# Seven half products for the first feed-forward matrix, and an earlier first expert row

## The chip, the cores and the metric

The kernel runs on one core of a Trainium2 chip, in one launch. The metric is the device time of the execution in microseconds; less is better. All data are 32-bit floats. Each `nc.tensor.matmul` of such data appears in the trace as two pairs of a weight load and a matmul record, so the counts of PE records in the rows are twice the counts in the code.

## The reference, cut to what matters

Two stacked networks work on 256 tokens of 1024 features. The first has two layers of a mixer (convolution and gated linear attention), cross attention to a memory, and a SwiGLU feed-forward of width 2816. The second has two layers (latent attention, then a pooling mixer), each closed by a layer of product-key experts: eight heads, sixteen experts for each head and token, each expert a row of 1024 + 1024 floats in a table.

```python
D_FF = 2816
def swiglu(x, w_in, w_out):
    g, u = jnp.split(x @ w_in, 2, axis=-1)
    return (jax.nn.silu(g) * u) @ w_out

def _peer(h, w_q, k1, k2, u_tab, v_tab):
    q = (h @ w_q).reshape(b, l, PEER_HEADS, 2, PEER_HALF)
    s1 = einsum('blhc,hnc->blhn', q[..., 0, :], k1); s2 = einsum('blhc,hnc->blhn', q[..., 1, :], k2)
    v1, i1 = lax.top_k(s1, 16); v2, i2 = lax.top_k(s2, 16)
    # the 16 best of the 256 sums v1 + v2, their expert numbers i1 * 128 + i2, softmax gates g
    a = gelu(einsum('ted,td->te', u_tab[idx], h))
    return einsum('te,ted->td', g * a, v_tab[idx])
```

## The kernel before

Activations lie feature-major, as eight blocks of 128 features by 256 tokens (`x3`). Weights come from one array `panels` of 2 MB panels through a ring of four slots (`weight_ring`). SyncE's queue (`stream`) loads them strictly in the order of a list (`A_PANELS`, then `BC_PANELS`): the load of panel j waits until panel j-4, which lies in the same slot, has been used, and every later load waits behind it. Matmul results go to four PSUM banks in turn (`Ring`, `bank`, `filled`, `full`, `free`); the order of the tiles is written out in `A_TILES` and `BC_TILES`.

**Feed-forward of a layer of the first network.** The first matrix has 11 panels `("fi", i)`, each of four blocks of 1024 x 128: gate, up, gate, up. PE multiplies each block in eight matmuls of 128 x 128 weights with 256 columns of `x3` (`several_tiles` for panel 0, `full_panel` for the others, line 302 and 315). ACT takes the silu of a gate tile (line 909), DVE multiplies it with the up tile into `hid` (line 1109). Between two `fi` panels the list has one panel `("mod", i)` for the second network's modulation vectors: DVE (`modulation`, lines 1066 and 1071) multiplies it with a broadcast vector and sums along the row, in four instructions of 1024 elements, or in eight in the panels whose outputs are needed for the context too (f < 16, that is `mod` 0 to 3; `mod` 1 + i stands beside panel i). Both operands lie in SBUF. So `fi` panels use two of the ring's slots alternately and `mod` panels the other two: panel i + 2 of `fi` can be loaded only when PE has ended panel i. GpSimd has nothing to do there. The second matrix (`fo`, line 806) needs all of `hid` for its first output tile. Before `fi`, a layer norm runs: DVE's lines 472 and 492, ACT's line 502 (`norm_out` counts its blocks).

**Expert layer.** `peer_pe` computes 16 query tiles from panels `pq` (four tiles each) and the scores from panel `pk` (the keys, half a panel). The first two query tiles of the first 128 tokens come first, then head 0's scores. On DVE `first_eight` finds the best eight experts of head 0 (line 1195 to 1213, signal `eight_made`), so that GpSimd can begin to gather; `select` finds the others, head by head (`idx_made`). `peer_pool` (line 1667) issues 512 indirect DMAs in all, 256 for each expert layer: row s brings, for each of 128 tokens, one table row of 8 KB, 1 MB in all, into a buffer. DVE dots the first half with the token (line 1639), ACT makes the weight and a diagonal matrix (lines 1576 to 1590), and PE adds the weighted second half into PSUM (line 1495, signal `row_used`); in `beside`, PE does the remaining query tiles between the rows. `Buffers` hands out the row buffers in turn: eight in the arena ("near"; number 0 lies over the norm's scratch, so the first row waits for `norm_out`, which ACT's line 1736 signals), and halves of the ring's slots ("far") as their panels are done with: two at the start (lent until panel `pq3` is loaded into them, after row 10), two from row 12, two from row 48, two from row 80 and two from row 112. The load of `pq3` (or `pq7` in the second expert layer) thus happens after the gathers have begun.

Of the kernel before, what the change touches and what calls it, by code (L numbers as in the profile page):

```python
# [23 lines left out]
P = 128  # L24
# [34 lines left out]
for i in range(11):  # L59
# [6 lines left out]
            + [("pq", 0), ("pk", 0), ("pq", 1), ("pq", 2), ("pq", 3)])  # L66
C_PANELS = ([("pin", 1), ("pin", 0), ("grp", 0), ("pout", 0), ("pout", 1)]
            + [("pq", 4), ("pk", 1), ("pq", 5), ("pq", 6), ("pq", 7)])
BC_PANELS = B_PANELS + C_PANELS
assert len(B_PANELS) % SLOTS == 0  # L70
# [12 lines left out]
def peer_tiles(l):  # L83
    def stage(name, *numbers, per):
# [22 lines left out]
             ("pin", 0): ("pin", 1), ("pk", 1): ("ps", 15),  # L107
             **{("fo", i): ("fo", min(((i + 1) * FO_CHUNKS - 1) // KF, KD - 1)) for i in range(FO_PANELS)}}
# [32 lines left out]
F_MEM, F_END = columns([("pad", A_SHARE), ("sg", 4 * T), ("hid", KF * T)])  # L141
# [12 lines left out]
LENT = HOME + 2  # L154
JOINS = {"pq1": 12, "pq2": 48, "pq3": 80, "pk": 112}
# [14 lines left out]
class Buffers:  # L170


    def __init__(self, panel_list, l, landed_before=()):
        at = {"pk": panel_list.index(("pk", l)), **{f"pq{i}": panel_list.index(("pq", 4 * l + i)) for i in range(1, 4)}}
        queue = deque(("near", i) for i in range(HOME))
        last, uses = {}, dict(landed_before)
        lent = [("far", 2 * (at["pq3"] % SLOTS) + half) for half in range(2)]
        for place in lent:
            queue.append(place)
            last[place] = "pq0"  # L180
        self.place, self.landed, self.after, self.panel = [], [], [], []
        for s in range(HEADS * TOPK):
            for name, first in JOINS.items():
                if s == first:
                    for half in range(2):
# [4 lines left out]
            if s >= LENT or place not in lent:  # L190
                queue.append(place)
# [23 lines left out]
def build_program(nc, panels, vec_a, vec_b, consts, mask_in, acts, tables, c_rows, out):  # L215
    with ExitStack() as ctx:
# [4 lines left out]

        def sem(name):
            if name not in sems:
                sems[name] = ctx.enter_context(nc.semaphore(name))
# [386 lines left out]
        sg = cut(F_MEM, "sg", "p (f t) -> p f t", f=4)  # L611
# [7 lines left out]
        for layer in range(DEPTH):  # L619
            first = layer == 0  # L620
            head = 1 if first else 0
            with nc.Block() as block:
# [26 lines left out]
                def _(pe):  # L649
# [143 lines left out]
                    e.several_tiles(e.panel("fi", 0), "fi", range(4), KD, x3, T,  # L793
                                 lambda k: pe.wait_ge(sem("norm_out"), 2 * KD + k + 1))
                    for i in range(1, 11):
                        full_panel("fi", i, x3)
                    for i in range(KD):
                        bank = e.bank("fo", i)
                        for k in range(KF):
# [3 lines left out]
                            if i == 0:  # L803
                                rd.read_wait("fi", 2 * k + 1)
# [9 lines left out]
                def _(act):  # L814
# [91 lines left out]
                    for i in range(KF):  # L906
                        if i >= 4:
                            rd.read_wait("fi", 2 * i - 7)
                        ins = nc.scalar.activation(sg[:, i % 4, :], rd.full("fi", 2 * i)[:, 0:T], ACT.Silu)
                        rd.free(ins, "fi", 2 * i)  # L910
# [1352 lines left out]
```

## Time and profile before

| | before |
|---|---|
| median of 3 runs | 2598.45 us (2597.75 to 2601.43) |
| profiled execution, whole | 2601.41 us |
| its span, first to last instruction | 2599.5 us |
| PE busy | 2316.6 us, 89% |
| DVE busy | 1541.7 us, 59% |
| ACT busy | 746.8 us, 29% |
| GpSimd (POOL) busy | 585.8 us, 23% |
| moved by DMA | 777.46 MB, of which 536.90 MB by the gathers |

The span has four kinds of stretches in time: the first network's layers (0 to about 500 and 500 to about 1000 us), in which PE is nearly always busy; the second network's mixers; and the two expert layers' gathers (about 1171 to 1825 and 1923 to 2579 us), in which the DMA engines are full. A timeline row gives start, duration, engine, line, operation, operands and count, and in brackets the idle time before it and what ended that. A row of a window table gives, after the window and its length, busy time and count of PE, PE's weight loads, DVE, ACT and POOL, then the granted clock as a share, the DMA share and GB/s.

### The profile page before, as it was taken

What the parts mean: (1) busy time and instruction counts of PE and PEld (TensorE: products, weight loads), DVE (VectorE), ACT (ScalarE), POOL (GpSimd) and SP (SyncE); (2) the same over time, 40 slices, a digit from 0 to 9 for tenths busy, and PEclk for the clock granted to TensorE, in tenths of its full rate; (3) what the DMA queues carried; (4) which work ended last, traced back from release to release, by engine and by line L of the source; (5) the groups of instructions that cost most, each with busy time, mean ns of one, the idle gap of its engine ahead of it and who ended that gap; (6) DMA issues with size and microseconds to landing.
All of it is one profiled execution on the core that took longest, in us unless ns stands there. A gap on an engine that the chain in (4) does not pass through costs nothing.

```text
span 2599.5 us, 24812 instructions
## 1 busy us (share of the span) xinstructions
PE 2316.6 (89%) x8390; PEld 1510.3 (58%) x8390; DVE 1541.7 (59%) x3761; ACT 746.8 (29%) x2150; POOL 585.8 (23%) x529
## 2 busy tenths in 40 slices
PE   9999999999999999998988778777989987778776
PEld 8678888876888888585543323222765433233222
DVE  4744632265445313456777777776376777677775
ACT  2322100122220003333333333432333333233333
POOL 0000000000000000005444453453024443544442
PEclk9999999999999999999999999999999999999999
DMA  7324586442438853219999999999659999999996
GB/s 301 130 76 184 223 325 261 156 157 98 169 123 315 316 193 137 91 65 394 419 421 420 419 416 414 408 421 420 242 220 421 420 420 420 417 417 416 401 421 277
DMA packets 92750, 777.46 MB, mean 299 GB/s; under 512 B 10320, under 2 KB 11472, under 8 KB 12496
## 3 DMA queue, kind: packets, MB, share of 16 engines
q0 software_dynamic: 73728, 536.90, 50.0%
q1 hardware_dynamic: 18896, 238.99, 24.1%
q8 instruction: 66, 1.08, 0.2%
q14 instruction: 60, 0.49, 0.1%
HBM read 774.80 MB, written 1.05 MB: 298 GB/s over the span
## 4 chain that ended last, share of the span: by engine, by line
DMA 28%; PE 18%; POOL 6%; DVE 5%; issue 3%; ACT 2%; POOLq 0%; ACTq 0%
DMA weight_ring<-tables,arena 17%; DMA arena<-tables,arena 11%; PE misc L1495 7%; POOL arena L1667 4%; PE tile L302 3%; POOL weight_ring L1667 3%; PE tile L315 2%; DVE arena L1639 1%; DVE weight_ring L1639 1%; PE tile L1404 1%; PE tile L1449 1%; PE misc L1835 1%; PE tile L325 1%; ACT arena L1590 0%; PE tile L1812 0%
## 5 line engine op out<-in xcount | busy, mean ns | idle before, releaser
L1495 PE MATMUL misc<-arena 128*128 128x512 f32 x1216 | 583.3, 617 | 145.3 <-ACT arena L1590 145.3
L1667 POOL DMA_INDIRECT arena<-tables,arena x304 | 349.5, 1150 | 802.5 <-DVE arena L1241 408.7
L1639 DVE CUSTOM_DVE_ANT_0 arena<-arena,memT 128x1024 f32<-128x1024 f32 x304 | 371.4, 1224 | 220.8 <-DMA arena<-tables,arena 218.7
L1495 PE MATMUL misc<-weight_ring,arena 128*128 128x512 f32 x832 | 392.4, 610 | 102.8 <-ACT arena L1590 102.4
L1495 PEld LDWEIGHTS misc<-arena 128*128 128x128 f32 x1216 | 225.9, 194 | 437.4 <-ACT arena L1590 228.9
L302 PE MATMUL tile<-xT,weight_ring 128*128 128x256 f32 x1792 | 388.6, 379 | 0.0
L302 PEld LDWEIGHTS tile<-xT,weight_ring 128*128 128x128 f32 x1792 | 340.3, 190 | 47.9 <-issue 1.8
L1495 PEld LDWEIGHTS misc<-weight_ring,arena 128*128 128x128 f32 x832 | 150.7, 191 | 317.5 <-ACT arena L1590 174.9
L1639 DVE CUSTOM_DVE_ANT_0 weight_ring<-weight_ring,memT 128x1024 f32<-128x1024 f32 x208 | 254.2, 1224 | 117.7 <-DMA weight_ring<-tables,arena 116.4
L1576 ACT ACTIVATE arena<-arena 128x2 f32<-128x2 f32 x258 | 52.4, 203 | 803.3 <-DVE arena L1639 803.0
L1667 POOL DMA_INDIRECT weight_ring<-tables,arena x208 | 230.6, 1108 | 112.3 <-issue 53.1
L302 PE MATMUL tile<-arena,weight_ring 128*128 128x256 f32 (+1 forms) x904 | 208.0, 391 | 3.1 <-PEq L570 2.7
L302 PEld LDWEIGHTS tile<-arena,weight_ring 128*128 128x128 f32 x904 | 173.7, 192 | 35.6 <-issue 11.7
L1590 ACT ACTIVATE arena<-cst,arena 128x128 f32<-128x128 f32 x512 | 174.2, 386 | 2.5 <-PE misc L1495 2.4
L806 PE MATMUL tile<-arena,weight_ring 128*128 128x256 f32 x704 | 152.6, 379 | 0.0
L806 PEld LDWEIGHTS tile<-arena,weight_ring 128*128 128x128 f32 x704 | 133.8, 190 | 18.2
L1079 DVE SCALAR_TENSOR_TENSOR xT<-xT,tile 128x256 f32<-128x256 f32 x48 | 20.2, 421 | 189.3 <-PE tile L806 121.1
L1583 ACT ACTIVATE arena<-arena 128x1 f32<-128x1 f32 x512 | 123.3, 287 | 10.5
L1404 PEld LDWEIGHTS tile<-arena,weight_ring 128*128 128x128 f32 x448 | 85.8, 192 | 62.0 <-issue 56.3
L439 ACT ACTIVATE arena<-arena 128x256 f32<-128x256 f32 x72 | 26.8, 417 | 323.9 <-DVE arena L381 323.9
L2116 POOL MEMSET arena<- 128x1024 f32 x1 | 1.0, 951 | 525.4 <-PE tile L302 525.4
L1404 PE MATMUL tile<-arena,weight_ring 128*128 128x256 f32 x448 | 117.3, 382 | 0.0
(292 smaller groups left out, 2376.8 us busy)
## 6 DMA issues: line engine op xcount, KB each, us to landing
weight_ring<-panels SPq DMA_DIRECT2D x109, 2048.0 KB, 8.0
arena<-tables,arena POOLq DMA_INDIRECT x304, 15.1
weight_ring<-tables,arena POOLq DMA_INDIRECT x208, 19.4
arena<-c_rows SPq DMA_DIRECT2D x2, 1024.0 KB, 22.0
weight_ring<-panels SPq DMA_DIRECT2D x1, 1536.0 KB, 10.9
cst<-consts SPq DMA_DIRECT2D x1, 1224.0 KB, 26.2
xT<-acts SPq DMA_DIRECT2D x1, 1024.0 KB, 5.1
memT<-acts SPq DMA_DIRECT2D x2, 512.0 KB, 7.5
```

The costliest lines, as they stand in the source:

```text
L302: ins = nc.tensor.matmul(bank[:, 0:N], w[:, c:c + P], rhs[:, k, 0:N], start=(k == 0), stop=(k == K - 1))
L315: ins = nc.tensor.matmul(banks[j][:, 0:N], w[:, c:c + P], rhs[:, k, 0:N], start=(n == 0), stop=(n == K - 1))
L325: ins = nc.tensor.matmul(bank[:, :], lhs[:, k, j * P:(j + 1) * P], w[:, off + k * width:off + k * width + 512], start=(k == 0), stop=(k == ...
L439: nc.scalar.activation(sq[:, f, :], xc[:, f, :], ACT.Square).then_inc(sem("norm_sq"), 1)
L806: ins = nc.tensor.matmul(bank[:, 0:T], w[:, at:at + P], hid[:, k, :], start=(k == 0), stop=(k == KF - 1))
L1404: ins = nc.tensor.matmul(bank[:, 0:T], w[:, c:c + P], hp[:, k, :], start=(k == 0), stop=(k == KD - 1))
L1495: ins = nc.tensor.matmul(M[2 * a + b][:, :], diag[:, s % NDIAG, :], slot(rows, s)[:, D + b * 512:D + (b + 1) * 512], start=first_row, stop ...
L1576: nc.scalar.activation(gelu[:, c:c + width], dot[:, c:c + width], ACT.Gelu).then_inc(sem("gelu_made"), 1)
L1583: nc.scalar.activation(weight[:, c:c + 1], gelu[:, c:c + 1], ACT.Copy, scale=gate[:, n % 2, k:k + 1]).then_inc(sem("weight_made"), 1)
L1590: nc.scalar.activation(diag[:, s % NDIAG, :], ident, ACT.Copy, scale=weight[:, c:c + 1]).then_inc(sem("diag_made"), 1)
L1639: nc.vector.tensor_tensor_reduce(out=u, in0=u, in1=ht[:, n // PH, :], scale=1.0, scalar=0.0, op0=ALU.mult, op1=ALU.add, accum_out=dot[:, c ...
L1667: pool.indirect_dma_start(slot(rows, s), None, tables, bass.IndirectOffsetOnAxis(idx[:, n % 2, k:k + 1], 0)).then_inc(landing(rows, s), 16)
```

## The change

It has three parts.

1. **Query weights packed ahead of the rows.** The first two query tiles share a panel with the keys (`pk`), the next twelve fill `pq1` to `pq3`, and the last two are half a panel ("tail") that goes to the place of scores not made yet (`last_queries`). There is no panel `pq0`, so every panel of the expert layer is loaded before the gathers begin. Row buffers: near 1 to 7, near 0, then one half slot (that of the first two queries' weights), two more from row 14, two from 32, two from 64 and one from 112.
2. **Best expert's row first.** `first_eight` writes the best expert of head 0 as soon as the two score lists have their maxima (signal `best_made`, two more DVE instructions of 128 x 1); row 0 waits for that, row 1 for `eight_made`. The wait for `norm_out` moves to the row that uses near 0, row 7.
3. **The first feed-forward matrix by seven half products.** Tokens and contraction are cut in half, gate and up blocks form the columns' halves: per panel and per pair of blocks, seven products of 512 x 128 weights with 128 columns take the place of eight. GpSimd makes four sums and differences of weight blocks (128 x 512 each) for each of the 22 pairs of a layer, in place `tsum` (four pairs deep), each waiting for the one before; DVE makes four of `x3` (`xsum`) after the norm, and puts the products together in eight instructions per panel; the silu and the last product take 512 columns at once. PE runs two products that need no sums, then waits for all eight weight sums of its panel.

Parts 1 and 2 as a diff:

```diff
 B_PANELS = ([("zi", 0), ("zi", 1), ("uq", 0), ("uq", 1), ("ukv", 0), ("wo", 0), ("wo", 1)]
-            + [("pq", 0), ("pk", 0), ("pq", 1), ("pq", 2), ("pq", 3)])
+            + [("pk", 0), ("pq", 1), ("pq", 2), ("pq", 3)])
-LENT = HOME + 2
-JOINS = {"pq1": 12, "pq2": 48, "pq3": 80, "pk": 112}
+JOINS = {"pq1": 14, "pq2": 32, "pq3": 64, "pk": 112}
+HALF = PANEL // 2
-        queue = deque(("near", i) for i in range(HOME))
+        queue = deque(("near", i) for i in [*range(1, HOME), 0])
+        queue.append(("far", 2 * (at["pk"] % SLOTS)))
...
             chain(nc.vector.tensor_copy(i16f[:, :, 0:8], i16[:, :, 0:8]))
+            chain(nc.vector.scalar_tensor_tensor(out=idf[:, 0:1], in0=i16f[:, 0, 0:1], scalar=float(NK),
+                                                 in1=i16f[:, 1, 0:1], op0=ALU.mult, op1=ALU.add))
+            nc.vector.tensor_scalar(idx[:, 0, 0:1], idf[:, 0:1], float(l * NEXP), None, ALU.add
+                                    ).then_inc(sem("best_made"), 1)
...
-                if s == 0:
-                    pool.wait_ge(sem("eight_made"), l + 1)
+                if s < 2:
+                    pool.wait_ge(sem("eight_made" if s else "best_made"), l + 1)
...
-                if s == 0:
+                if rows.place[s] == ("near", 0) and rows.after[s] is None:
                     pool.wait_ge(sem("norm_out"), KD * (l + 2))
...
-                    if BC_PANELS[j] in (("pq", 3), ("pq", 7)):
-                        sp.wait_ge(sem("row_used"), HEADS * TOPK * (BC_PANELS[j][1] // 4) + LENT)
+                def tail(j):
+                    if BC_PANELS[j] in (("pq", 3), ("pq", 7)):
...
+                        sp.dma_start(last_queries, panels[NPANELS + l, :, 0:HALF]).then_inc(sem("tail_landed"), 16)
```

Part 3, on PE, GpSimd and DVE:

```diff
-                    for i in range(1, 11):
-                        full_panel("fi", i, x3)
+                    def product(bank, at, block, a, rhs):
+                        for k in range(KD // 2):
+                            ins = nc.tensor.matmul(bank[:, at + a * P:at + (a + 1) * P], block(a)[:, k * P:(k + 1) * P],
+                                                   rhs(k), start=(k == 0), stop=(k == KD // 2 - 1))
+                    for i in range(11):
+                        w = e.panel("fi", i)
...
+                        banks = [e.bank("fi", 4 * i + j) for j in range(2)]
+                        for a in range(2):
+                            product(banks[0], 0, plain(0), a, rows_of(0, first_half))
+                        for a in range(2):
+                            product(banks[1], 0, plain(1), a, rows_of(KD // 2, first_half))
+                        pe.wait_ge(sem("weights_summed"), 4 * (2 * i + 2))
+                        pe.wait_ge(sem("x_summed"), 2)
...
+                    for u in range(KF):
+                        n = A_PANELS.index(("fi", u // 2))
+                        if u == 0:
+                            rd.full("ox", KD - 1)
+                        if u == 2:
+                            rd.full("xo", KD - 1)
+                        if u % 2 == 0:
+                            pool.wait_ge(sem(f"panel_landed{n % SLOTS}"), panels_landed(n, 0 if first else AHEAD))
+                        if u >= 4:
+                            rd.full("fi", 4 * (u // 2 - 2) + 3)
...
+                        nc.gpsimd.tensor_tensor(t1, b12, b11, ALU.subtract).then_inc(sem("weights_summed"), 1)
+                        pool.wait_ge(sem("weights_summed"), 4 * u + 1)
+                        nc.gpsimd.tensor_tensor(t2, b22, t1, ALU.subtract).then_inc(sem("weights_summed"), 1)
...
+                    for i in range(KF // 2):
+                        one = rd.full("fi", 4 * i)
+                        nc.vector.tensor_copy(u4, pairs(one, 0)).then_inc(sem("u_step"), 1)
+                        dve.wait_ge(sem("u_step"), 4 * i + 1)
+                        ins = nc.vector.tensor_tensor(u2, pairs(one, T), u4, ALU.add)
...
+                        modulation(1 + i)
+                        dve.wait_ge(sem("silu_made"), i + 1)
...
+                        nc.vector.tensor_tensor(hid[:, 2 * i:2 * i + 2, :], up[:, :, :], gated[:, :, :], ALU.mult
+                                                ).then_inc(sem("hid_made"), 1)
```

## Rows read from the trace of the kernel before

**Rows 1.** Busy time by stage (window table; its columns are told above).
```profile
281.00:420.00 139.00, 139.00 (x645) 122.36 (x644) 68.27 (x127) 9.52 (x23) 0.00 (x0) 1.00 0.79 302
...
1230.00:1800.00 570.00, 460.86 (x1131) 201.86 (x1130) 419.32 (x1045) 202.47 (x667) 260.56 (x230) 0.99 1.01 418
```

**Rows 2.** Timeline of PE: matmuls of 256 columns, and of 128.
```profile
281.23 64.05 PE L302 MATMUL tile<-xT,weight_ring 128*128 128x256 f32 x296
...
1152.64 3.51 PE L333 MATMUL misc<-ones 128*128 128x128 f32 x30
```

**Rows 3.** Timeline of DVE in the feed-forward: silu product, then a modulation.
```profile
281.50 0.42 DVE L1109 TENSOR_TENSOR arena<-tile,arena 128x256 f32<-128x256 f32 x1 [0.44 <-PE tile L315]
281.84 1.21 DVE L1066 CUSTOM_DVE_ANT_0 arena<-weight_ring,arena 128x1024 f32<-128x1024 f32 x1
...
282.98 1.22 DVE L1071 CUSTOM_DVE_ANT_0 weight_ring<-weight_ring,arena 128x1024 f32<-128x1024 f32 x1
```

**Rows 4.** DMA issues, window 281 to 282: KB, us to landing.
```profile
weight_ring<-panels SPq DMA_DIRECT2D x1, 2048.0 KB, 7.6
```

**Rows 5.** Timeline of POOL at the start: the only passes over data.
```profile
0.74 0.20 POOL L923 MEMSET ones<- 128x128 f32 x1 [0.29 <-POOLq L2257]
...
1.21 0.95 POOL L928 MEMSET arena<- 128x1024 f32 x1
```

**Rows 6.** Timelines of DVE, then POOL, over the first gathered rows.
```profile
1177.36 1.23 DVE L1639 CUSTOM_DVE_ANT_0 arena<-arena,memT 128x1024 f32<-128x1024 f32 x1
...
1180.49 1.23 DVE L1639 CUSTOM_DVE_ANT_0 arena<-arena,memT 128x1024 f32<-128x1024 f32 x1 [1.89 <-DMA arena<-tables,arena]
...
1177.65 1.75 POOL L1667 DMA_INDIRECT arena<-tables,arena  x1 [0.30 <-issue]
1179.71 0.94 POOL L1667 DMA_INDIRECT arena<-tables,arena  x1 [0.30 <-issue]
1180.95 1.58 POOL L1667 DMA_INDIRECT arena<-tables,arena  x1 [0.30 <-issue]
```

**Rows 7.** Timelines of DVE and ACT: the layer norm ahead of the first matrix.
```profile
266.18 1.09 DVE L492 TENSOR_TENSOR arena<-arena 128x256 f32<-128x256 f32 x3
...
271.28 0.60 ACT L502 ACTIVATE xT<-arena,va 128x256 f32<-128x256 f32 x1 [0.19 <-DVE arena L492]
```

**Rows 8.** Timelines of DVE, ACT and POOL: what the first gathers wait for.
```profile
1164.40 0.17 DVE L1197 CAST arena<-arena 128x16 f32<-128x16 uint32 x1
...
1167.83 0.17 DVE L1213 TENSOR_SCALAR arena<-arena 128x8 uint32<-128x8 f32 x1
...
1166.36 4.03 ACT L1736 ACTIVATE xT<-arena,scaled 128x256 f32<-128x256 f32 x8
...
1171.30 1.08 POOL L1667 DMA_INDIRECT arena<-tables,arena  x1 [142.53 <-ACT xT L1736]
1172.68 0.94 POOL L1667 DMA_INDIRECT arena<-tables,arena  x1 [0.31 <-issue]
```

**Rows 9.** Chain that ended last, in order of time: issue and flight of rows.
```profile
1172.68 7.79 DMA arena<-tables,arena
...
1210.95 14.71 DMA arena<-tables,arena
...
1963.18 14.70 DMA arena<-tables,arena
```

**Rows 10.** Timeline of PE over the first rows.
```profile
1182.93 3.42 PE L1495 MATMUL misc<-arena 128*128 128x512 f32 x4 [7.64 <-ACT arena L1590]
...
1187.48 1.88 PE L1495 MATMUL misc<-arena 128*128 128x512 f32 x4
...
1190.50 1.88 PE L1495 MATMUL misc<-arena 128*128 128x512 f32 x4
```

**Rows 11.** DMA issues, windows 1171 to 1172 and 1213 to 1214: KB, us to landing.
```profile
arena<-tables,arena POOLq DMA_INDIRECT x1, 5.9
...
weight_ring<-panels SPq DMA_DIRECT2D x1, 2048.0 KB, 11.8
```

More of the change, by code:

```diff
@@ L174, in __init__ @@
         at = {"pk": panel_list.index(("pk", l)), **{f"pq{i}": panel_list.index(("pq", 4 * l + i)) for i in range(1, 4)}}
-        queue = deque(("near", i) for i in range(HOME))
+        queue = deque(("near", i) for i in [*range(1, HOME), 0])
         last, uses = {}, dict(landed_before)
[L177 to L180, printed above, removed]
+        queue.append(("far", 2 * (at["pk"] % SLOTS)))
+        last[queue[-1]] = "pq0"
         self.place, self.landed, self.after, self.panel = [], [], [], []
@@ L184, in __init__ @@
                 if s == first:
-                    for half in range(2):
+                    for half in ((1,) if name == "pk" else range(2)):
                         place = ("far", 2 * (at[name] % SLOTS) + half)
@@ L189, in __init__ @@
             place = queue.popleft()
-            if s >= LENT or place not in lent:
-                queue.append(place)
+            queue.append(place)
             held = last.get(place)
@@ L905, in _ @@
                     apply_act(act, 2, va, VEC_A, "ln2_g", "ln2_b", head + 1)
[L906 to L910, printed above, removed]
+                    for i in range(KF // 2):
+                        rd.read_wait("fi", 4 * i + 3)
+                        nc.scalar.activation(gated[:, :, :], gated[:, :, :], ACT.Silu).then_inc(sem("silu_made"), 1)
                     if layer == DEPTH - 1:
@@ L1106, in _ @@
                     apply_dve(dve, 2, head + 1)
-                    for i in range(KF):
-                        rd.read_wait("fi", 2 * i)
-                        ins = nc.vector.tensor_tensor(hid[:, i, :], rd.full("fi", 2 * i + 1)[:, 0:T], sg[:, i % 4, :],
-                                                      ALU.mult)
-                        rd.free(ins, "fi", 2 * i + 1)
-                        if i % 2:
-                            modulation(1 + i // 2)
+                    half = KD // 2
@@ L1438, in first_scores @@
                 e.filled(ins, "first", l)
-            w = e.panel("pq", 4 * l)
+            w = e.panel("pk", l)
+            keys = w[:, HALF:]
             for a in range(TT):
@@ L1663, in peer_pool @@
                 elif rows.panel[s]:
-                    rd.full("pq", 16 * l + 4 * int(rows.panel[s][2:]) + 3)
+                    rd.full("pq", 16 * l + 4 * int(rows.panel[s][2:]) + 1)
                 if rows.after[s] is not None:
@@ L2192, in peer @@
         k12 = np.stack([a["peer_k1_2"][l], a["peer_k2_2"][l]], axis=1)
-        wq = four(a["peer_w_q_2"][l])
-        return {"pq": lambda i: wq(i % 4), "pk": lambda i: pad(k12.transpose(3, 0, 1, 2).reshape(P, -1))}
+        wq = lambda first, count: feature_panel(a["peer_w_q_2"][l], [tile(first + j) for j in range(count)])
+        return {"pq": lambda i: wq(4 * (i % 4) - 2, 4), "tail": wq(14, 2),
+                "pk": lambda i: np.concatenate([wq(0, 2)[:, :HALF], k12.transpose(3, 0, 1, 2).reshape(P, -1)], axis=1)}
     made = {
@@ L2209, in lay_out @@
     panels += [made[s](i) for s, i in C_PANELS]
+    panels += [peer(l)["tail"] for l in range(DEPTH)]
     vec_a = np.stack([np.concatenate(
```

138 lines of the change are left out of this document (114 added, 24 removed).

## The prediction

> **What bounds the kernel now.** Read the window table first. In the first network's feed-forward PE is busy for all of the 139 us from 281 to 420, DVE for half of them, the DMA engines for 0.79, and POOL for none [rows 1]. In the gather the DMA engines are full (share 1.01, 418 GB/s) while PE, DVE and POOL all have room [rows 1]. So there are two bounds: PE's stream of matmuls in the 11 `fi` panels of each of two layers, and the DMA engines in each of two gathers. A gathered row is 128 x 8 KB = 1.05 MB; at 420 GB/s that is 2.49 us, and nothing but fewer bytes or an earlier start shortens 256 of them. The timelines come next. PE's shows 296 records of 256 columns in 64.05 us, 0.216 us each, so a panel of 32 matmuls (64 records) takes 13.8 us; panel 0 ends at 281.2 [rows 2]. POOL's shows what the first gathers waited for: row 0 was issued when ACT had made `xT` (line 1736, needed since near 0 lies over the norm's scratch), although DVE had the eight experts already at 1168.0 [rows 8]. The chain that ended last goes through the rows' flights [rows 9], so time won at the head of a gather is won at its end.
>
> **Parts 1 and 2: the gathers.** The two scores' maxima are known when line 1197 ends at 1164.6; two tiny DVE instructions of about 0.2 each put `best_made` at 1165.0. The way from ACT's last signal (1166.36 + 4.03 = 1170.4) to POOL's issue took 0.9 [rows 8], so row 0 goes out at about 1165.8 in place of 1171.3. Row 1 waits for `eight_made`, now 1168.0 + 0.4, so 1169.3 in place of 1172.7: from row 1 on the stream is 3.4 us earlier. An unhindered first row lands 5.9 after its issue [rows 11], so row 1 lands at 1175.2 (before: 1172.68 + 7.79 = 1180.5 [rows 9]). Row 17 landed at 1210.95 + 14.71 = 1225.7 [rows 9], 45.2 after row 1, though 16 rows need 39.9. The other 5.3 are the 2 MB of `pq3`, loaded at 1213 to 1225 in the midst [rows 11] (2.1 MB at 420 GB/s = 5.0), and a short dry spell. With all panels loaded ahead, row 17 lands at 1175.2 + 39.9 = 1215.1, 10.6 earlier.
>
> What then comes late is the row buffers. Nine serve until row 23, so row k waits for PE's use of row k - 9. PE takes 3.01 us a row while it does queries beside (1187.48 to 1190.50 [rows 10]), more than the DMA's 2.49. PE's first row can come only about 1.2 earlier than before, ending near 1184.8, since DVE reaches it after the same selection at 1177.4 (and no longer waits 1.9 for row 1, but does 0.4 more [rows 6]). Row 20 then goes out at 1184.8 + 11 x 3.01 = 1217.9, where 1215.1 + 3 x 2.49 - 5.9 = 1216.7 was wanted: about 1.5 lost. So 9 us per gather. In the second gather row 17 landed at 1963.18 + 14.70 = 1977.9 [rows 9], with the same load in its way; I take 8.5. Together **-17.5 us**, with bounds of -8 (only the two panel loads are saved, or PE's pitch eats the early start) and -22. The panels moved ahead (`pq3`, tail) load on SP's queue while PE does the last tiles and the norm, when the DMA engines stand nearly idle; SP's new wait for the scores has only later panels behind it. Hidden; uncovered, 3 MB would be 7.5 us.
>
> **Part 3, PE alone.** A record of 128 columns took (3.51 - 0.28) / 29 = 0.1116 us [rows 2], slightly over half of 0.216. A panel is 7 x 8 matmuls, 112 records: 12.5 us in place of 13.8, -1.3 a panel, and one product is 1.79.
>
> **Part 3, what feeds PE.** Two prices are not in the trace. First, a POOL pass over 512 columns with two operands. The nearest rows are memsets: 0.20 for 128 columns, 0.95 for 1024 [rows 5], so 0.84 ns a column and 0.09 fixed. One pass of that rate is 0.52, two are 0.95, three (two reads and a write) 1.38. I take 1.2 with the hand-over to the next, since each pass waits for the one before and the three accesses will hardly all overlap. The Trainium skill (GPSIMD Engine Reference, 3.1) gives 4497 ns for such an addition of 2048 columns; a quarter is an estimate of 1.12, and with it for 1.2 the sum below would fall by some 10 us. No run here shows it yet.
>
> Second, whether POOL and DVE hinder each other. Where a gather's issue began during DVE's line 1639, which reads two operands from SBUF, it took 1.75 and 1.58 instead of 0.94, and both ended 0.81 after that DVE instruction did (1178.59 and 1181.72) [rows 6]: POOL's read was held until DVE was done. The modulations are the same instruction form, 1.22 long and 1.14 apart [rows 3]. So each POOL pass and each two-operand DVE instruction exclude each other, I assume both ways, in turn. The rows show only the one way, for a short read. The Trainium skill (SBUF — State Buffer, "Who interferes with whom") has it both ways: a DVE instruction with two SBUF inputs and a GpSimd one that reads SBUF block each other for a whole instruction, whoever is first. The trace agrees for POOL's side.
>
> Now per layer. *Panel 0*: the sums of `x3` need the last normalized block, at 271.9 [rows 7]; two dependent DVE passes (0.7 each) end at 273.3, five products remain (8.9): 282.2, +1.0. POOL's passes for panel 1 start when the last `xo` tile is there, just ahead of the norm's eight multiplies at 266.2 [rows 7]; they hold some of them by up to 1.2, +2. *Panel 1*: its sums are early, -1.3. *Panels 2 to 4* follow modulations of eight instructions. DVE has there 8 x 1.14 + eight PSUM instructions of 0.42 [rows 3] + 0.6 = 13.2 if no pass meets a modulation, 22.8 if each lets one pass in; the middle is 18.0, +4.2 each. *Panels 5 to 10*: the loop is the end of panel i, load of panel i + 2 into its slot 7.6 [rows 4], eight passes 9.6, the five products behind the sums 8.9, for two panels: 26.1 + S, S being the DVE time let in, 0 to 5.2 (4 x 1.14 + 0.6). The middle gives 14.35 a panel, +0.5 each. Sum: 3 - 1.3 + 12.6 + 3.1 = **+17.4 a layer, +34.8**. Queued behind PE's wait for sums is all of `fi`; behind DVE's modulation, the next panel's banks; on SP, behind a late `mod`, the next `fi`. ACT's silu and `hid` at the end hide behind the 22 first `fo` matmuls (9.5 us).
>
> **The sum.** The profiled execution took 2601.4, its span 2599.5; the median of the runs is 3.0 below it. +34.8 - 17.5 = +17.3: 2618.7 for such an execution, **2616** for the median.
>
> **The rivals.**
> *POOL does not hold the stage (faster).* The rows show a held index read, not a held pass; streams that only interleave would not add S. Then panels 5 to 10 take 26.1 / 2 = 13.05, 2 to 4 DVE's 13.2, panel 0 +1: about -7 a layer, -14, with the gathers -31.5: **2567**. With passes of 0.52, PE sets the pace, -11 a layer: 2559. The point from which it decides: passes plus what is let in, below 2 x 12.5 - 7.6 - 8.9 = 8.5 us for eight. For it: POOL is idle all through [rows 1]. Against: rows 6.
> *It balances (same).* Passes of 0.95, held: panels 2 to 4 17.0, 5 to 10 13.35: +8 a layer, +16 - 17.5: **2597**.
> *PE's clock falls as well (slower still).* After 7.6 us without work, PE's first four records took 3.42 in place of 1.88 [rows 10]. Waits of 4 us in each second panel would cost some 1.7 each time, +8 a layer: **2632**. With passes of 1.38 and all of S let in: 2 to 4 +10, 5 to 10 +2.5 each, +48 a layer: about 2677, the far end.
> *The gathers gain only 8*: 2625, inside the slower case.
>
> **How the numbers follow.** Slower by the forecast mechanism (2605 to 2650, clock and 8 us gather included) 0.57; POOL not in the way 0.34; balance 0.09. The likeliest case is 2616. The range 2562 to 2648 leaves out the PE-paced end (0.08) and the far slow end (0.1). A difference of 0.2%, 5 us, is about what a measurement here can tell. Faster 0.35, same 0.07, slower 0.58.
>
> **What the changed profile would show.** PE in the 11 panels: 12.5 apart if PE paces; if I am right, about 18 for panels 2 to 4 and 14 to 15 later, with idle ahead of the third product ended by POOL. POOL's passes near 1.1 alone and longer beside modulations; modulations no longer 1.14 apart. First gather near 1166, the second 3.5 later, no 2 MB load after them, the row 17 landing 9 us earlier relative to the norm's end. I am wrong if POOL's passes are well below 0.9 or DVE and POOL run side by side without stretching.

## The result, and the profile after

The changed kernel took **2663.3 us** (median of 4 runs, 2652.1 to 2670.1), the kernel before 2598.1: ratio 1.0245, 95% interval 1.0208 to 1.0281. It is slower, as forecast, but by 65 us where 18 were forecast, and the time lies above the range's upper end of 2648. A second set of four runs of the same kernel gave 2661.2 (2652.6 to 2662.8). The profiled execution has a span of 2650.3, the shortest of the first four, so the two traces differ by 50.8 and not by 65.

| | before | after | difference |
|---|---|---|---|
| first layer, `fi` stage (first product to first `fo` matmul) | 152.0 | 188.1 | +36.1 |
| second layer, the same | 152.0 | 186.3 | +34.3 |
| first gather, end of the first maxima to the last row's landing | 660.4 | 652.6 | -7.8 |
| second gather, the same | 662.3 | 654.6 | -7.7 |
| second network ahead of the first maxima (from `fo` of layer 2) | 253.6 | 250.4 | -3.2 |
| the rest | | | -0.9 |

So the gathers gave what was promised, nearly, and the feed-forward lost twice what was forecast (70.4 us in two layers for 34.8). The windows of the changed kernel (columns as in [rows 1]; the second one lies in the row stream, which begins 60 us later than before):

```profile
281.00:420.00 139.00, 115.23 (x937) 113.80 (x937) 108.82 (x165) 5.05 (x8) 93.27 (x58) 0.90 0.63 241
...
1300.00:1860.00 560.00, 453.71 (x1112) 198.80 (x1110) 412.63 (x1026) 201.30 (x661) 262.45 (x227) 0.98 1.01 418
```

Against [rows 1], PE is busy for 115 of the 139 us instead of all of them, POOL for 93 instead of none, DVE for 109 instead of 68. Over the whole `fi` stage of the first layer DVE is busy for 141 us instead of 72: 36 of the 69 more are new work (108 in the run without sums, below), and the other 33 are instructions that have become longer. The granted clock is 0.90 instead of 1.00. The row stream is unchanged, at 418 GB/s.

What PE waits for in the first layer's `fi` stage (who waits, for whom: us in total, times, longest):

```profile
PE tile L805 <- POOL arena L1004: 26.7, 6, 8.1
PE tile L805 <- DVE arena L1205: 5.2, 3, 4.2
PE tile L805 <- ACT xT L505: 3.1, 4, 0.9
```

Line 1004 is the last of POOL's four passes for a pair of blocks, line 1205 one of the DVE instructions that put products together and so free a bank. PE's timeline shows these waits, and what comes behind them (panels 1, 2, 7, 8 and 9; x48 are three products on sums, 24 matmuls of two records each):

```profile
289.42 5.52 PE L805 MATMUL tile<-arena 128*128 128x128 f32 x48
...
309.99 7.03 PE L805 MATMUL tile<-arena 128*128 128x128 f32 x48 [7.16 <-POOL arena L1004]
...
396.44 8.12 PE L805 MATMUL tile<-arena 128*128 128x128 f32 x48 [6.44 <-POOL arena L1004]
...
411.54 5.52 PE L805 MATMUL tile<-arena 128*128 128x128 f32 x48
...
432.34 7.28 PE L805 MATMUL tile<-arena 128*128 128x128 f32 x48 [8.13 <-POOL arena L1004]
```

Two things are to be seen: panels 2, 5, 7 and 9 wait 4 to 8 us for sums, and the three products behind such a wait take 7.0 to 8.2 in place of 5.5. The granted clock in that stretch of panel 7 (396.5 to 404.4) is 0.67, part of it at 1.2 GHz; in panel 8's (411.6 to 416.9) it is 1.00, 2.4 GHz.

DVE's modulations, beside no pass of POOL and then beside passes, and POOL's passes in the same way:

```profile
288.68 1.22 DVE L1142 CUSTOM_DVE_ANT_0 arena<-weight_ring,arena 128x1024 f32<-128x1024 f32 x1
...
302.14 2.27 DVE L1147 CUSTOM_DVE_ANT_0 weight_ring<-weight_ring,arena 128x1024 f32<-128x1024 f32 x1
...
304.34 2.27 DVE L1142 CUSTOM_DVE_ANT_0 arena<-weight_ring,arena 128x1024 f32<-128x1024 f32 x1
```

```profile
262.33 1.27 POOL L1000 TENSOR_TENSOR arena<-weight_ring,arena 128x512 f32<-128x512 f32 x1
263.67 1.27 POOL L1002 TENSOR_TENSOR arena<-weight_ring 128x512 f32<-128x512 f32 x1
...
303.41 2.12 POOL L1000 TENSOR_TENSOR arena<-weight_ring,arena 128x512 f32<-128x512 f32 x1
305.61 2.12 POOL L1002 TENSOR_TENSOR arena<-weight_ring 128x512 f32<-128x512 f32 x1
```

Alone a modulation is 1.22 long and 1.14 apart, as in [rows 3], and a pass 1.27 long and 1.35 apart. Where they meet both run at a pitch of 2.20: one pass, one modulation, one pass, in turn.

POOL at the head of the first gather (the first maxima, with all their numbers, are there at 1230.75):

```profile
1231.59 1.09 POOL L1791 DMA_INDIRECT arena<-tables,arena  x1 [136.47 <-DVE arena L1317]
1235.09 0.94 POOL L1791 DMA_INDIRECT arena<-tables,arena  x1 [2.41 <-DVE arena L1334]
...
1251.81 0.94 POOL L1791 DMA_INDIRECT arena<-tables,arena  x1 [5.61 <-PE misc L1619]
1254.93 1.03 POOL L1791 DMA_INDIRECT arena<-tables,arena  x1 [2.18 <-PE misc L1619]
```

Row 0 goes out 0.8 after the maxima and row 1 at 4.3; before it was 6.9 and 8.3 [rows 8]. Then a new wait shows: from row 9 on POOL waits for PE's use of a row, 3.0 us apart.

### The profile page after: what moved, and what is told of

It reads as the page before. It is cut to its first block, busy times and chain, and to the rows that moved or that the text cites. A ratio compares the mean times of both kernels' runs of the same rounds, so it can differ in the third digit from the quotient of the medians.

```text
span 2650.3 us, 27306 instructions
## 1 busy us (share of the span) xinstructions
PE 2306.1 (87%) x9446; PEld 1539.6 (58%) x9446; DVE 1681.8 (63%) x3927; ACT 746.2 (28%) x2128; POOL 866.0 (33%) x705
## 4 chain that ended last, share of the span: by engine, by line
DMA 23%; PE 21%; POOL 6%; DVE 6%; issue 3%; ACT 1%; POOLq 0%; ACTq 0%; DVEq 0%
DMA weight_ring<-tables,arena 16%; PE misc L1619 10%; DMA arena<-tables,arena 8%; POOL arena L1791 3%; PE tile L305 3%; POOL weight_ring L1791 3%; PE tile L1534 3%; PE tile L318 2%; DVE weight_ring L1763 1%; DVE arena L1763 1%; PE misc L1966 1%; PE tile L328 1%; PE tile L1943 0%; PE tile L1944 0%; ACT arena L1714 0%
## 5 line engine op out<-in xcount | busy, mean ns | idle before, releaser
L1619 PE MATMUL misc<-arena 128*128 128x512 f32 x1160 | 556.9, 613 | 145.7 <-ACT arena L1714 145.4
L1619 PE MATMUL misc<-weight_ring,arena 128*128 128x512 f32 x888 | 424.3, 610 | 95.0 <-ACT arena L1714 95.0
L1763 DVE CUSTOM_DVE_ANT_0 arena<-arena,memT 128x1024 f32<-128x1024 f32 x290 | 353.5, 1223 | 168.1 <-DMA arena<-tables,arena 165.7
L998 POOL TENSOR_TENSOR arena<-weight_ring 128x512 f32<-128x512 f32 x44 | 65.7, 1493 | 586.6 <-PE tile L793 450.4
L305 PEld LDWEIGHTS tile<-arena,weight_ring 128*128 128x128 f32 x904 | 171.6, 190 | 34.5 <-issue 11.4
L805 PE MATMUL tile<-arena 128*128 128x128 f32 x1056 | 138.8, 298 | 52.8 <-POOL arena L1004 52.5
L805 PEld LDWEIGHTS tile<-arena 128*128 128x128 f32 x1056 | 135.6, 213 | 55.4 <-POOL arena L1004 54.8
L1147 DVE CUSTOM_DVE_ANT_0 weight_ring<-weight_ring,arena 128x1024 f32<-128x1024 f32 x96 | 155.1, 1651 | 0.0
L862 PE MATMUL tile<-arena,weight_ring 128*128 128x256 f32 x704 | 152.6, 379 | 0.0
L862 PEld LDWEIGHTS tile<-arena,weight_ring 128*128 128x128 f32 x704 | 133.6, 190 | 18.1
L305 PE MATMUL tile<-xT,weight_ring 128*128 128x256 f32 x512 | 112.0, 379 | 0.0
## 6 DMA issues: line engine op xcount, KB each, us to landing
weight_ring<-tables,arena POOLq DMA_INDIRECT x222, 17.4
```

The costliest lines, as they stand in the source:

```text
L305: ins = nc.tensor.matmul(bank[:, 0:N], w[:, c:c + P], rhs[:, k, 0:N], start=(k == 0), stop=(k == K - 1))
L805: ins = nc.tensor.matmul(bank[:, at + a * P:at + (a + 1) * P], block(a)[:, k * P:(k + 1) * P], rhs(k), start=(k == 0), stop=(k == KD // 2 ...
L862: ins = nc.tensor.matmul(bank[:, 0:T], w[:, at:at + P], hid[:, k, :], start=(k == 0), stop=(k == KF - 1))
L998: nc.gpsimd.tensor_tensor(t1, b12, b11, ALU.subtract).then_inc(sem("weights_summed"), 1)
L1147: ins = nc.vector.tensor_tensor_reduce(out=w, in0=w, in1=cond[:, 0, :], scale=1.0, scalar=0.0, op0=ALU.mult, op1=ALU.add, accum_out=mod_su ...
L1619: ins = nc.tensor.matmul(M[2 * a + b][:, :], diag[:, s % NDIAG, :], slot(rows, s)[:, D + b * 512:D + (b + 1) * 512], start=first_row, stop ...
```

## The experiments

**Theory.** In panels 5 to 10 a pair of panels is set by one closed chain: PE's last product frees the slot, the load into it, eight passes of POOL, the five products behind the sums. The passes are longer than forecast because POOL and DVE exclude each other wherever DVE reads two operands from SBUF, the load is longer beside another load, and PE comes out of its wait with a slow clock. **Rivals:** the half products themselves are slow (128 columns, eight DVE instructions a panel); POOL is slow by itself and DVE has no part; and for the gathers, that their gain came with part 3.

**Parts 1 and 2 alone.** The kernel before with the first diff of the change and nothing of part 3.

> Parts 1 and 2 alone: the packed panels, the early tail and the best expert's row first, with the eight whole products and without any sum on POOL. In the changed kernel each gather ended 7.85 us earlier after the end of the first maxima than before (to the last row's landing: 652.55 for 660.4, and 654.45 for 662.3). If this gain belongs to parts 1 and 2 alone, it comes again, twice: 2598.1 - 15.7 = 2582. If it came with part 3 (other places of the transfers, POOL or SP late), the time is 2590 to 2598. Row 17 should land 52 after the end of the first maxima, the last row 652.5.

Measured: 2583.5, ratio 0.9943 (0.9927 to 0.996), 14.6 less than before. From the first maxima to the last landing it took 652.9 and 653.9. The gain belongs to these parts, and part 3 costs 2662 - 2583.5 = 79 on top of them.

**The change once more.**

> The changed kernel once more, unaltered: its four times ranged from 2652 to 2670, while the kernel before keeps within 5. If the spread comes from which of DVE's modulations meet which of POOL's passes and from PE's clock after the waits, the two feed-forward stages alone change from one execution to the next (36 us more than before in each, give or take 4 to 9), and the gathers stay at 652.5 and 654.5. If it comes from the transfers, the gathers change too. Time 2652 to 2670.

Measured: 2661.2 (2652.6 to 2662.8). Its profiled execution, again the shortest, has 188.1 and 186.4 for the two `fi` stages and 652.9 and 654.9 for the gathers: as in the first. So the terms above stand, but what makes other executions 10 to 18 longer isn't seen in a trace. Over the first four runs the mean granted clock went from 0.978 (2652.1) to 0.972 (2670.1); in the second four, 2652.6 and 2659.9 both had 0.976. Whether the clock makes the spread is not shown.

**No sums.** Passes only for the first four of a layer's 22 pairs of blocks; from panel 2 on PE multiplies old sums and does not wait.

```diff
-                        pe.wait_ge(sem("weights_summed"), 4 * (2 * i + 2))
+                        pe.wait_ge(sem("weights_summed"), 4 * min(2 * i + 2, 4))
...
+                        if u >= 4:
+                            continue
                         nc.gpsimd.tensor_tensor(t1, b12, b11, ALU.subtract).then_inc(sem("weights_summed"), 1)
```

> The changed kernel with POOL's sums left out from the fifth block of weights on, so that from panel 2 on PE multiplies stale sums and waits for none. If the seven products are limited by POOL's sums and by what these meet, PE now sets the pace: 12.5 a panel from panel 1 on, modulations 1.14 apart again, the feed-forward 8 to 10 shorter than before in each layer, and the whole 2582 - 18 = 2564. If the products themselves are the slow part (weight loads of 128 columns, DVE's eight instructions a panel, the 2 MB loads), the panels stay at 14 or above and the time above 2600.

Measured: 2568.6 (two runs). From panel 1 on the panels are 12.51 apart, also where DVE has eight modulations a panel, and the two stages take 145.0 and 143.9. PE's timeline in panel 4:

```profile
325.35 3.74 PE L805 MATMUL tile<-xT,weight_ring 128*128 128x128 f32 x32
328.92 5.52 PE L805 MATMUL tile<-arena 128*128 128x128 f32 x48
334.28 1.95 PE L805 MATMUL tile<-arena,weight_ring 128*128 128x128 f32 x16
```

The half products cost what the forecast had (12.5). The first rival falls: all of the loss is in the feeding of sums.

**Modulations on 8 columns.** All passes stay; the modulations of the `fi` stage read 8 of 1024 columns.

```diff
-                            w = ring[:, (n % SLOTS) * PANEL + j * D:(n % SLOTS) * PANEL + (j + 1) * D]
+                            width = 8 if i else D
+                            at = (n % SLOTS) * PANEL + j * D
+                            w = ring[:, at:at + width]
...
```

> The changed kernel with all POOL sums, but with the 56 modulations of the feed-forward reduced from 1024 columns to 8 (their sums are wrong then). If POOL and DVE exclude each other, POOL's passes are 1.27 long and 1.35 apart throughout, and a pair of panels takes load 8.4 + eight passes 10.8 + five products 9.0 = 28.2, 14.1 a panel from panel 2 on: the feed-forward 4 to 8 longer than before in each layer, the whole 2588 to 2600. If POOL's passes are long for another reason (the 2 MB loads, PE's reads), they keep 1.55 in the mean and the whole stays above 2630.

Measured: 2622.0, 22 above the range given, though far from 2661. POOL's passes have a mean of 1.30 (1.54 in the changed kernel), as expected; from panel 3 on a pair of panels takes 30.1 to 31.1 and not 28.2. The difference is on PE's timeline:

```profile
395.75 7.25 PE L805 MATMUL tile<-arena 128*128 128x128 f32 x48 [4.13 <-POOL arena L1004]
402.84 1.95 PE L805 MATMUL tile<-arena,weight_ring 128*128 128x128 f32 x16
```

After a wait of 4.13 the three products take 7.25, 1.7 more (granted clock 0.76), and they stand in the chain: load 8.1 + passes 10.9 + products 9.0 + 1.7 and 0.3 of hand-overs make 30.0, and 30.8 with the load of 8.9 that this pair had (it took 31.0). So POOL without DVE still loses against before; it costs 18.3 and 17.2 a layer, and DVE another 17 to 18. The second rival is half right.

**The second operand from PSUM.** The second operand of the modulations is 256 values of a PSUM bank (`M[0]`), read four times over, in place of 1024 values in SBUF.

```diff
-                                        out=w, in0=w, in1=cond[:, 0, :], scale=1.0, scalar=0.0,
+                                        out=w.rearrange("p (a n) -> p a n", a=4),
+                                        in0=w.rearrange("p (a n) -> p a n", a=4),
+                                        in1=M[0][:, 0:T].unsqueeze(1).broadcast_to([P, 4, T]), scale=1.0, scalar=0.0,
...
```

> The changed kernel with the second operand of each modulation read from a PSUM bank instead of SBUF (their sums are wrong then); number, width and place of the instructions stay. If POOL is held only by DVE instructions with two operands in SBUF, passes and modulations run side by side: passes 1.27 to 1.3, modulations near 1.2, and the whole as without modulations, 2617 to 2630. If any DVE pass over SBUF holds POOL (or the write into SBUF does), the pairs stay 2.2 apart and the whole at 2650 to 2665.

Measured: 2617.6, as without modulations. Timelines of DVE and of POOL in the same 3 us:

```profile
301.94 1.22 DVE L1142 CUSTOM_DVE_ANT_1 arena<-weight_ring,misc 128x1024 f32<-128x1024 f32 x1
303.08 1.22 DVE L1149 CUSTOM_DVE_ANT_1 weight_ring<-weight_ring,misc 128x1024 f32<-128x1024 f32 x1
```

```profile
302.10 1.27 POOL L1000 TENSOR_TENSOR arena<-weight_ring,arena 128x512 f32<-128x512 f32 x1
303.44 1.27 POOL L1002 TENSOR_TENSOR arena<-weight_ring 128x512 f32<-128x512 f32 x1
```

Same engines, same number and width of instructions, same place, and neither is stretched. The trace names DVE's operation differently here (`ANT_1`, because of the repeated operand); the run with the condition vectors in PSUM, below, has the old one (`ANT_0`), 1.22 long, beside passes of 1.30 in the mean. It is the pair of SBUF operands that excludes POOL, not DVE's work nor its write to SBUF. The Trainium skill (SBUF — State Buffer, "Who interferes with whom") states both halves of this: a DVE instruction with two SBUF inputs contends with a GpSimd instruction that reads SBUF, and one with at most one SBUF input, outside the 2-port modes, does not. These rows agree.

**PE kept at work in its waits.** Small matmuls on ones ahead of the wait for sums in panels 2, 5, 7 and 9.

```diff
+                        keep_running({2: 60, 5: 30, 7: 48, 9: 60}.get(i, 0))
                         pe.wait_ge(sem("weights_summed"), 4 * (2 * i + 2))
```

> The changed kernel with 60, 30, 48 and 60 small matmuls on ones (0.11 us each at full speed) ahead of PE's wait for the sums in panels 2, 5, 7 and 9, so that PE works through most of that wait. In the changed kernel the three products behind these waits took 7.0, 8.2, 8.1 and 7.3 us where 5.5 is their time at full speed, with a granted clock near half. If PE's five products stand in the loop of a pair of panels and the clock's fall is lost time, each wait gives back 1.5 to 2.7, 8 to 9 a layer: 2661 - 17 = 2644. If the time between DVE and POOL sets the pair and PE only waits for them, nothing changes: 2655 to 2665.

Measured: 2677.4, slower. (The granted clock behind such waits, in panels 7 and 9 of the changed kernel, was 0.67 and 0.75, not near half.) The filler was sized wrong: each matmul is two records, 60 took 13.56, longer than the wait.

```profile
304.84 13.56 PE L336 MATMUL misc<-ones 128*128 128x128 f32 x120
318.24 5.52 PE L805 MATMUL tile<-arena 128*128 128x128 f32 x48
```

The products behind the filler are back at 5.52, so the clock part holds; the time says nothing. With 28, 14, 22 and 28:

> As the run with the small matmuls ahead of the waits, with 28, 14, 22 and 28 of them in place of 60, 30, 48 and 60: each turned out to be two records of 0.11, so that 60 took 13.4 where the wait was 7.2, and PE came late by itself. Now they take 6.3, 3.1, 4.9 and 6.3, less than the waits they stand before. If PE's slow clock after a wait is lost time of the chain, the products behind the four waits take 5.5 in place of 7.0 to 8.2, and the whole 2640 to 2650. If it costs nothing, 2655 to 2665.

Measured: 2646.4, 15 less than the change by the medians; the fastest executions (2645.3 and 2652.1) are 7 apart, and the two stages of their traces 8.4. In panel 9:

```profile
421.99 6.42 PE L336 MATMUL misc<-ones 128*128 128x128 f32 x56
429.06 5.63 PE L805 MATMUL tile<-arena 128*128 128x128 f32 x48 [0.65 <-POOL arena L1005]
```

The clock's fall was lost time in the chain, 7 to 15 of the 79 us. That is not its whole price: in panel 4, which has no filler, PE now waited 7.16 in the first layer, and the products behind took 6.98.

**The slot released early.** The third product on weights as loaded goes ahead of the sums, and SP waits for it and for POOL instead of the panel's last product.

```diff
+                elif stage == "fi":
+                    sp.wait_ge(sem("plain_made"), i + 1)
+                    sp.wait_ge(sem("weights_summed"), 4 * (2 * i + 2))
...
+                        third = e.bank("fi", 4 * i + 2)
+                        for a in range(2):
+                            ins = product(third, T, plain(3), a, sums_of(4))
+                        ins.then_inc(sem("plain_made"), 1)
                         pe.wait_ge(sem("weights_summed"), 4 * (2 * i + 2))
```

> The changed kernel with the fourth product (the third that needs weights as loaded) moved ahead of the wait for the sums, and the panel's slot given to the next load when POOL's eight passes and that product are done, instead of at the panel's last product. If the pair of panels is set by the chain load 8.4, eight passes 14.2, PE's products 9 to 12, taking the products out of it leaves DVE and POOL as the bound: 13.5 a panel for panels 5 to 10 (eight passes and five two-operand instructions in turn) and 18 for 2 to 4, the feed-forward some 17 longer than before in each layer, the whole 2610 to 2625. If the slot's release is not in the chain, the pairs stay at 34 and the whole at 2650 to 2665.

Measured: 2637.5, 24 less than the change, 12 above the range given (the two stages 180.7 and 181.7). PE's products are in the chain, as the theory has it. What is left is more than DVE and POOL: the panel's load now goes out 0.42 behind the modulation's on SP's queue. DMA issues between 304 and 305:

```profile
weight_ring<-panels SPq DMA_DIRECT2D x2, 2048.0 KB, 10.4
```

The first landed after 8.2 and the second, POOL's panel, after 12.7, some 4 us later than a load alone. That this is the whole of the 12 us was not tested in this run; the last two runs on the feed-forward bear on it.

**Condition vectors in PSUM.** They are copied there by two DVE instructions a layer, and the modulations read the copy.

```diff
+                            near = cond_copy if i else cond
...
-                                        out=w, in0=w, in1=cond[:, 0, :], scale=1.0, scalar=0.0,
+                                        out=w, in0=w, in1=near[:, 0, :], scale=1.0, scalar=0.0,
...
+                    nc.vector.tensor_copy(cond_copy[:, 0, :], cond[:, 0, :]).then_inc(sem("cond_copied"), 1)
```

> The changed kernel with the two condition vectors copied into PSUM ahead of the panels, the modulations reading them from there (results unchanged). If the two operands from SBUF are what holds POOL, this is the run with the foreign PSUM operand over again, now with true sums: passes 1.3, modulations 1.2, a pair of panels load 8.2 + passes 10.9 + products 9.0 + clock 1.7 = 30, the whole 2612 to 2625. If the hold came back with the true operand, 2650 to 2665.

Measured: 2617.2 (2610.7 to 2623.6). The first layer took 171.0 with pairs of 30.5; the second 162.6, where the panels had fallen into another rhythm, 14.5 and 13.7 in turn, with waits of 0.8 to 2.2 and no slow product behind them. So the same program has two rhythms, and the one with short waits keeps the clock (granted 0.99 from 805 to 940, against 0.95 from 341 to 437).

**PSUM and early release together.**

> Both at once: condition vectors in PSUM, and the slot given to the next load when POOL's passes and the third plain product are done. Then nothing of the chain is left: POOL needs 10.9 a panel, a slot's round is passes 10.9 + load 8.2 to 13 = 19 to 24 for two panels, both below PE's 25. PE sets the pace, 12.5 from panel 2 on, panel 0 still 5 late: the feed-forward 5 to 7 shorter than before in each layer, the whole 2570 to 2576, below both kernels and below parts 1 and 2 alone (2583.5). If the two loads that SP issues together (12.7 each) or SP's order hold POOL, 13.5 to 14 a panel and 2590 to 2605.

Measured: 2579.5, ratio 0.9923 (0.9907 to 0.994): 4 us below parts 1 and 2 alone, though the intervals of the two ratios overlap, and 4 above the range given. The panels are 12.5 to 13.1 apart but for panel 3 (16.2 and, in the second layer, 19.6) and panel 0. PE's and POOL's timelines show why:

```profile
322.65 5.62 PE L810 MATMUL tile<-arena 128*128 128x128 f32 x48 [3.32 <-POOL arena L1008]
```

```profile
311.50 1.64 POOL L1002 TENSOR_TENSOR arena<-weight_ring 128x512 f32<-128x512 f32 x1 [11.00 <-DMA weight_ring<-panels]
```

POOL waited 11 us for panel 3, which SP had sent out behind a modulation panel, with 12.7 to landing.

**Panels ahead of modulations on SP.** As above, and each `fi` load is issued before the `mod` load that stood ahead of it.

```diff
+            order = list(range(ahead, n))
+            for at in range(len(order) - 1):
+                if panel_list[order[at]][0] == "mod" and panel_list[order[at + 1]][0] == "fi":
+                    order[at], order[at + 1] = order[at + 1], order[at]
+            for j in order:
```

> The kernel with the condition vectors in PSUM and the early slot release, and on SP's queue each panel of the first matrix issued ahead of the modulation panel that stood before it. In the run without this swap the panel's load went out 0.42 after the modulation's, which waits for DVE, and both took 8 and 12.7; POOL got panel 3 at 311.4 and PE waited 3.3 for its sums (first layer; a 19.0 panel in the second). If SP's order is what is left, the panel's load goes out when its slot is free and lands in 8.3 to 10, panels 2 to 10 are 12.5 to 12.7 each, and the whole is 3.1 + 6.5 shorter: 2570, give or take 4. If the late panel 3 came from DVE's eight modulations in panels 0 to 2, it stays at 2577 to 2582.

Measured: **2571.2**, ratio 0.9889 (0.9873 to 0.9906), the fastest of the kernels that make all sums, and clear of parts 1 and 2 alone (0.9927 to 0.996). The stages take 145.5 and 145.4, nearly as without sums (145.0 and 143.9). Window table of the first layer from panel 0's end on:

```profile
286.00:412.00 126.00, 125.77 (x1123) 125.42 (x1123) 97.82 (x196) 6.31 (x10) 95.05 (x72) 1.00 0.85 336
```

PE is busy for 125.8 of 126 us at a clock of 1.00, with POOL and DVE at work beside it, 95 and 98 us.

**The first row held for the eight best.** Parts 1 and 2 alone, the head start of the best expert undone.

```diff
-                    pool.wait_ge(sem("eight_made" if s else "best_made"), l + 1)
+                    pool.wait_ge(sem("eight_made"), l + 1)
```

> Parts 1 and 2 alone, with the first row held until the eight best are known, like the second: the best expert's head start undone, the packing and the later wait for the norm kept. Row 0 then goes out some 3.5 later and row 1 some 1.2 later. If the stream of rows is what is won, one row of head start is worth up to 2.5 us a gather, less what the row buffers take back at rows 17 to 20 (1.7): 1 to 2.5 a gather, 2585.5 to 2588.5. If the buffers take back all of it, 2583.5 as with it.

Measured: 2583.3, the same as with the head start (2583.5). POOL with the head start, and then without it:

```profile
1165.01 1.08 POOL L1679 DMA_INDIRECT arena<-tables,arena  x1 [136.46 <-DVE arena L1205]
1168.49 0.94 POOL L1679 DMA_INDIRECT arena<-tables,arena  x1 [2.40 <-DVE arena L1222]
...
1185.16 0.94 POOL L1679 DMA_INDIRECT arena<-tables,arena  x1 [5.56 <-PE misc L1507]
```

```profile
1165.91 1.08 POOL L1679 DMA_INDIRECT arena<-tables,arena  x1 [139.78 <-DVE arena L1222]
...
1182.42 0.94 POOL L1679 DMA_INDIRECT arena<-tables,arena  x1 [4.36 <-PE misc L1507]
```

The second execution stands 2.4 earlier as a whole (its first maxima are there at 1161.8, the other's at 1164.2). Counted from there, row 9 goes out at 20.7 without the head start and at 21.0 with it, and the rows up to 20 follow at PE's pitch of 3.0 in both. In the first gather row 9 lands at 30.7 with the head start and at 33.1 without, row 30 at 86.0 and 86.1, the last at 652.9 and 652.5: the lead is spent while PE holds the row buffers. The gain of the gathers is the packing and the wait for the norm that left row 0; the two weren't tried apart.

## Why the prediction was wrong in size, point by point

**Gathers: right within 2.** Row 0 was forecast 1.4 after the maxima's instruction and went out at 0.8, row 1 at 4.9 and went at 4.3. Row 17 landed 9.3 and 9.0 earlier relative to the maxima where 9.1 was forecast after the row buffers' 1.5. But the buffers' loss comes after row 17: from row 17 to row 20 the first gather took 9.1 us, before 7.4. The end is 7.8 and 7.7 earlier, 15.5 in place of 17.5. That row 0 goes out early, which the sum began with, is worth nothing by the last run.

**PE alone: right.** 12.51 a panel, where 12.5 was forecast.

**POOL's pass: nearly right.** 1.27 alone and 1.35 apart, for 1.2 taken. The Trainium skill (GPSIMD Engine Reference, 3.1) made it 1.12, an estimate by a quarter of its figure; the row is 0.15 above that. With that 1.12 the forecast sum would have fallen by 6 (0.32 in each of nine panels, in two layers), not by 10 as the prediction says.

**Exclusion: right, and both ways.** A pass and a modulation in turn take 2.20, 0.29 less than their two pitches alone add up to (1.14 + 1.35).

**The feed-forward's sum: the failed step is panels 5 to 10.** First layer, us against before:

| | forecast | measured | |
|---|---|---|---|
| panel 0 | +3.0 | +4.6 | the norm's last block came 3.4 late (275.2 for 271.9 in [rows 7]), not 2 |
| panel 1 | -1.3 | -0.6 | 13.2 long, 0.5 of it a wait for DVE |
| panels 2 to 4 | +12.6 | +14.0 | 22.0, 17.8 and 15.6 long |
| panels 5 to 10 | +3.1 | +18.2 | 16.85 a panel in place of 14.35 |
| sum | +17.4 | +36.2 | +36.1 in the table of stages, by rounding |

In panels 2 to 4 the sum came near by luck. DVE was to hold each of them for 4.2; only panel 4 waited long for DVE (4.23), while panel 2 waited 7.16 for POOL, whose passes had begun when the load into panel 0's slot landed: the loop stood there already.

The mechanism of panels 5 to 10 was the one forecast, a loop over two panels. Each of its terms was set too small: 28.7 a pair was forecast, 31.8, 34.2 and 35.1 were measured. The last pair, on the timelines of PE and POOL and in the DMA issues between 408 and 409:

```profile
406.18 1.95 PE L805 MATMUL tile<-xT,arena 128*128 128x128 f32 x16
...
441.24 1.95 PE L805 MATMUL tile<-xT,arena 128*128 128x128 f32 x16
```

```profile
417.83 1.27 POOL L998 TENSOR_TENSOR arena<-weight_ring 128x512 f32<-128x512 f32 x1 [10.33 <-DMA weight_ring<-panels]
...
430.70 1.59 POOL L1004 TENSOR_TENSOR arena<-arena,weight_ring 128x512 f32<-128x512 f32 x1
```

```profile
weight_ring<-panels SPq DMA_DIRECT2D x1, 2048.0 KB, 9.5
```

From the release of panel 7's slot (408.16) to that of panel 9's (443.22) are 35.06: load 9.55 (taken 7.6 from [rows 4], which is a load alone; in the same trace of before, loads beside another took up to 9.8), hand-over 0.12, passes 14.46 (taken 9.6 + 2.6, the middle of what DVE could let in), and products 10.93 (taken 8.9, at the full clock). The first three are sizes. The last is the step that was thought wrongly, and not only sized: the slow clock stood apart as a rival, as if it were another case, though it follows from the forecast itself, where PE waits some 4 us in each second panel. Its price was good: 1.7 a wait and 8 a layer, read from [rows 10], for 1.5 to 2.7 and, by the filler matmuls, 7 to 15 in two layers. Forecast and that rival belonged in one sum, 2632; the lacking 31 to the measured median are the other three terms and the executions slower than the profiled one.

**Against the rivals.** "POOL does not hold the stage" gave 2567: it fell, with panels far from 13. Yet it describes the last kernel: with the port free, the slot released early and the loads in order the seven products pay, 2571.

## What to carry to other kernels

Work moved to GpSimd is not free because GpSimd was idle: look at whether DVE, beside it, reads two operands from SBUF, and give one of them a place in PSUM first. Where a stage becomes a closed loop (slot, load, passes, products), add all of its terms with their companions running, the clock after each forecast wait among them; each error of 2 us counts once a round. A head start of one transfer was worth nothing here, where the buffers run out before the stream is steady.

## What the runs showed of the hardware

- DVE instructions with two SBUF operands and POOL passes took strict turns, both held: 2.20 a pair, against 1.14 and 1.35 alone; DVE with one operand in PSUM wasn't held, 1.22 long beside passes of 1.27.
- Two 2 MB loads that one queue issued 0.42 apart landed after 8.2 and 12.7 (the slot released early, at 304); alone a load took 8.0 to 8.5 in the changed kernel (7.6 in [rows 4]).
- After waits of 4 to 8 us without work PE's next three products took 7.0 to 8.2 in the first layer of the changed kernel, in place of 5.5; after 0.6 to 2.2 they took 5.6, and right after filler matmuls 5.5. Between, the same wait gave either: 3.21 was followed by 7.25 and 3.54 by 5.62, both in the run with modulations on 8 columns.
- The clock moved the time outside the change, too: at the start of the second network 48 records of 256 columns took 13.5 before (clock 0.72, after a wait of 2.7) and 10.6 after (clock 1.00, after 2.5), which is most of the -3.2 in the table.
